# A two-layer transformer with a second block on eight cores: norms, attention probabilities and the weight split are reordered

## The diff under test

Five things. (1) Attention's queries, keys and values are computed from X as it is, turned with the gain; the root of the mean square is worked out meanwhile and put in as the scale with which ScalarE empties the banks. (2) In attention the exponential is written back into its bank, and VectorE reads the bank, scales it and writes at_probs; the score scale is folded into the head norm, two lows of heads move into the loop. (3) At the other norms VectorE scales two and a half tiles and ScalarE one and a half. (4) GpSimd begins the split of the second unit of four stages only after VectorE's part of the norm. (5) At the mixer TensorE picks the own rows of three tiles ahead of the transposes, in place of the products on constants, and those of the last tile behind them. The first warm-up has 12 products instead of 20.

```diff
+STAGE_UNITS = (0, 9 + 16 + 8, FFN1_UNIT, MIX_UNIT)
...
         def act_norm(a, at, src, dst, gain, toks=TT):
...
-            for t in range(toks // 2, toks):
-                last = nc.scalar.activation(dst[:, t, :], src[:, t, :], ACT.Copy, scale=stat[:, 12 + t:13 + t])
+            for t, c in ((2, slice(D // 2, D)), (3, slice(0, D))):
+                last = nc.scalar.activation(dst[:, t, c], src[:, t, c], ACT.Copy, scale=stat[:, 12 + t:13 + t])
...
         def dve_norm(v, ch, at, src, dst, gain, toks=TT):
...
-            for t in range(toks // 2):
-                last = nc.vector.tensor_scalar(dst[:, t, :], src[:, t, :], stat[:, 12 + t:13 + t], None, ALU.mult)
+            for t, c in ((0, slice(0, D)), (1, slice(0, D)), (2, slice(0, D // 2))):
+                last = nc.vector.tensor_scalar(dst[:, t, c], src[:, t, c], stat[:, 12 + t:13 + t], None, ALU.mult)
...
         def pe_attend(pe, at, H, KT, score, value, pbuf, pTbuf, between):
...
-                        pe.wait_ge(sc_exp, i - SC + 1)
+                        pe.wait_ge(sc_norm, i - SC + 1)
...
         def act_attend(a, at, H, KT, scale_of, pTbuf, between):
...
-                    if i >= SC:
-                        a.wait_ge(pt_bank, i - SC + 1)
-                    nc.scalar.activation(pbuf[:, i % SC, 0:n], PS[SC_BANKS[i % SC]][:, 0:n], ACT.Exp, bias=stat[:, 96 + i:97 + i],
+                    e = PS[SC_BANKS[i % SC]][:, 0:n]
+                    nc.scalar.activation(e, e, ACT.Exp, bias=stat[:, 96 + i:97 + i],
                                          scale=scale_of(i), accum_out=stat[:, 128 + i:129 + i]).then_inc(sc_exp, 1)
...
         def dve_attend(v, ch, at, H, KT, scale_of, pbuf, between):
...
-                    nc.vector.tensor_scalar(pbuf[:, j % SC, 0:n], pbuf[:, j % SC, 0:n], stat[:, 160 + j:161 + j], None,
+                    if j >= SC:
+                        v.wait_ge(pt_bank, j - SC + 1)
+                    nc.vector.tensor_scalar(pbuf[:, j % SC, 0:n], PS[SC_BANKS[j % SC]][:, 0:n], stat[:, 160 + j:161 + j], None,
                                             ALU.mult).then_inc(sc_norm, 1)
...
         def attn_pe(pe, at):
...
-            pe_norm(pe, at, XN)
+            pe.wait_ge(n_free, at.njob)
+            pe_transposes(pe, at, X)
             pe_n_pass(pe, at, hT_hi, hT_lo, KD, 2)
...
         def attn_act(a, ch, at):
...
-            act_norm(a, at, X, XN, lambda k: PR("norm_mix", 8 + k))
+            a.wait_ge(n_free, at.njob)
+            act_transposed(a, at, lambda k: PR("norm_mix", 8 + k))
+            act_square(TT - 1).then_inc(ss_ready, 1)
+            a.wait_ge(ms_ready, at.norm + 1)
+            nc.scalar.activation(stat[:, 8:12], stat[:, 4:8], ACT.Sqrt).then_inc(sd_ready, 1)
+            a.wait_ge(rs_ready, at.norm + 1)
+            at.norm += 1
...
-                nc.scalar.activation(qkv[:, t, blk * 512:blk * 512 + 512], PS[4 + t][:, :], ACT.Copy).then_inc(at_copy, 1)
-                nc.scalar.activation(qn[:, t, blk * 512:blk * 512 + heads * P], PS[4 + t][:, 0:heads * P], ACT.Square).then_inc(n_free, 1)
+                row_scale = stat[:, 12 + t:13 + t]
+                nc.scalar.activation(qkv[:, t, blk * 512:blk * 512 + 512], PS[4 + t][:, :], ACT.Copy, scale=row_scale).then_inc(at_copy, 1)
+                nc.scalar.activation(qn[:, t, blk * 512:blk * 512 + heads * P], PS[4 + t][:, 0:heads * P], ACT.Square,
+                                     scale=row_scale).then_inc(n_free, 1)
...
         def attn_dve(v, ch, at):
...
-            mean_squares(0, 32)
+            mean_squares(0, 32, AT_SCALE)
             low(range(2), AT_KV, lambda i: i)
             v.wait_ge(at_sd, 2)
             ch.link(nc.vector.reciprocal(at_rstd[:, 0:32], stat[:, 64:96]))
-            nc.vector.tensor_scalar(at_rstd[:, 48:80], at_rstd[:, 0:32], AT_SCALE, None, ALU.mult)
-            ch.link(nc.vector.tensor_scalar(at_rstd[:, 80:112], at_rstd[:, 0:32], -AT_SCALE, None, ALU.mult))
-            low(range(2, LATE), AT_KV + 2, lambda i: 2 + i)
 
             def late_heads(i):
+                if 2 <= i + 1 < LATE:
+                    low([i + 1], AT_KV + i + 1, lambda _: i + 1)
...
         def mixer_pe(pe, at, tp):
-            pe_norm(pe, at, XN)
-            pe.wait_ge(s_in, 64)
-
-            for nb in range(2):
-                for t in range(TT):
+
+            def own_rows_of(t):
+                for nb in range(2):
                     mm = nc.tensor.matmul(PS[4 + nb][0:HALO_N, :], sel[:, t, :], X[:, t, nb * 512:nb * 512 + 512],
                                           start=(t == 0), stop=(t == TT - 1))
-            mm.then_inc(ow_bank, 1)
+                return mm
+
+            pe.wait_ge(s_in, 64)
+            pe.wait_ge(n_free, at.njob - 1)
+            for t in range(TT - 1):
+                own_rows_of(t)
+            pe_normed(pe, at, XN)
+            pe.wait_ge(n_free, at.njob)
+            own_rows_of(TT - 1).then_inc(ow_bank, 1)
...
                 if u >= RING:
                     pool.wait_ge(w_used, u - RING + 1)
+                if u - 1 in STAGE_UNITS:
+                    pool.wait_ge(xn_ready, STAGE_UNITS.index(u - 1) + 1)
                 nc.gpsimd.tensor_tensor(w_hi[:, s, :], w_raw[:, s, :], zeros, ALU.add).then_inc(w_hi_done, 1)
...
-            pe_warm(pe, 20, w_hi[:, 0, 0:512], w_hi[:, 0, 0:P])
+            pe_warm(pe, 12, w_hi[:, 0, 0:512], w_hi[:, 0, 0:P])
```

More of the change, by code:

```diff
@@ L219, in build @@
             ("at_kT_lo", [P, AT_KV, S], F32R), ("at_tmp", [P, 1024]),
-            ("at_probs", [P, 4, S]), ("at_probs_T", [P, 2, TT, S]), ("at_rstd", [P, 112]), ("at_gain_turn", [P, 4, TT * 64]))
+            ("at_probs", [P, 4, S]), ("at_probs_T", [P, 2, TT, S]), ("at_rstd", [P, 48]), ("at_gain_turn", [P, 4, TT * 64]))
         sb("normed_place", [P, TT, D])
@@ L495, in dve_transposed, with act_square, act_added @@
                 at.tr += 1
-        def act_added(a, at, K, nbs, squares=XN):
+        def act_square(t):
+            return nc.scalar.activation(XN[:, t, :], X[:, t, :], ACT.Square, accum_out=stat[:, t:t + 1])
+        def act_added(a, at, K, nbs, tiles=TT):
             added = at.njob + (nbs - 1) * TT
@@ L503, in act_added @@
             nc.scalar.activation(stat[:, 191:192], zero[:, :], ACT.Sqrt)
-            for t in range(TT):
+            for t in range(tiles):
                 a.wait_ge(n_free, added + t + 1)
-                last = nc.scalar.activation(squares[:, t, :], X[:, t, :], ACT.Square, accum_out=stat[:, t:t + 1])
-            last.then_inc(ss_ready, 1)
+                last = act_square(t)
+            if tiles == TT:
+                last.then_inc(ss_ready, 1)
         def act_norm(a, at, src, dst, gain, toks=TT):
@@ L541, in pe_norm, with pe_normed @@
                 pe_warm(pe, WARM, cst[:, 0:512], ident)
+            pe_normed(pe, at, src, toks)
+        def pe_normed(pe, at, src, toks=TT):
             at.norm += 1
@@ L980, in ffn_act @@
                     n_advance(at, FF_GROUP, 2, TT)
-            act_added(a, at, FF_GROUP, 2)
+            act_added(a, at, FF_GROUP, 2, TT if layer else TT - 1)
         def ffn_dve(v, ch, at, layer):
@@ L1038, in pe_attend, with act_attend @@
             pe.wait_ge(oT_lo, H)
-        def act_attend(a, at, H, KT, scale_of, pbuf, pTbuf, between):
+        def act_attend(a, at, H, KT, scale_of, pTbuf, between):
             jobs = H * TT
@@ L1063, in act_attend, with dve_attend @@
                     nc.scalar.activation(hT_hi[:, h, :], PS[4 + h % 2][:, :], ACT.Copy).then_inc(oT_hi, 1)
-        def dve_attend(v, ch, at, H, KT, minus_scale_of, pbuf, between):
+        def dve_attend(v, ch, at, H, KT, scale_of, pbuf, between):
             jobs = H * TT
@@ L1073, in dve_attend @@
                     ch.link(nc.vector.reduce_max(stat[:, 64 + i:65 + i], PS[SC_BANKS[i % SC]][:, 0:n], AX_X))
-                    nc.vector.tensor_scalar(stat[:, 96 + i:97 + i], stat[:, 64 + i:65 + i], minus_scale_of(i), None, ALU.mult).then_inc(sc_max, 1)
+                    nc.vector.tensor_scalar(stat[:, 96 + i:97 + i], stat[:, 64 + i:65 + i], scale_of(i), -1.0, ALU.mult, ALU.mult).then_inc(sc_max, 1)
                 j = i - 1
@@ L1137, in at_turn_q, with at_row_scale @@
             return eng.tensor_tensor(o2, o2, tmp, ALU.add)
-        def at_row_scale(first):
-            return lambda i: at_rstd[:, first + 16 * (i // 16) + 4 * (i % TT) + (i // TT) % 4:][:, 0:1]
+        def at_row_scale(i):
+            return at_rstd[:, 16 * (i // 16) + 4 * (i % TT) + (i // TT) % 4:][:, 0:1]
         def at_high(j):
@@ L1228, in late_heads @@
                     turned([LATE + e], lambda i: late_bank(e))
-            act_attend(a, at, AT_H, TT, at_row_scale(48), at_pb, at_pT, late_heads)
+            act_attend(a, at, AT_H, TT, at_row_scale, at_pT, late_heads)
             ffn_load(a, 1)
@@ L1234, in attn_dve @@
         def attn_dve(v, ch, at):
-            dve_norm(v, ch, at, X, XN, lambda k: PR("norm_mix", 8 + k))
```

(14 more changed lines are left out.)

## The computation

```python
def rmsnorm(x, w):
    y = xf * lax.rsqrt(jnp.mean(xf * xf, axis=-1, keepdims=True) + NORM_EPS)
    return (y * w.astype(jnp.float32)).astype(x.dtype)
...
for i in range(DEPTH):                      # DEPTH = 2
    h = rmsnorm(x, norm_mix[i])
    x = x + (gla_mixer(h, ...) if i == 0 else attn_mixer(h, ...))
    x = x + conv_ffn(rmsnorm(x, norm_ffn[i]), ...)
...
def attn_mixer(h, w_qkv, q_norm, k_norm, w_out, cos, sin):   # 8 query heads, 2 key heads of 128
    proj = h @ w_qkv
    q = apply_rope(rmsnorm(q, q_norm).astype(jnp.float32), cos, sin).astype(h.dtype)
    k = apply_rope(rmsnorm(k, k_norm).astype(jnp.float32), cos, sin).astype(h.dtype)
    s = jnp.einsum('bkgqd,bksd->bkgqs', q_blk, k).astype(jnp.float32) * scale
    p = jax.nn.softmax(s, axis=-1).astype(v.dtype)
    return jnp.einsum('bkgqs,bksd->bkgqd', p, v)   # all heads, then @ w_out
...
# second block: parallel mixer (mLSTM and stick-breaking attention), cross-attention, PEER experts
```

## Baseline

| | |
|---|---|
| median of three runs | 1707.13 us (1687.24 to 1742.11) |
| the profiled execution's own time | 1680.97 us |
| its span, slowest core | 1679.2 us |
| granted TensorE clock, share of full speed, cores 0 to 7 | 0.948 to 0.935 |
| TensorE matmul busy | 1488.5 us, 89% |
| VectorE busy | 757.4 us, 45% |
| ScalarE busy | 429.3 us, 26% |
| GpSimd busy | 1029.6 us, 61% |
| chain that ended last, by engine | PE 79%, DVE 8%, issue 5%, POOL 3%, ACT 2% |

### Its profile

One profiled execution on the slowest core, in us unless ns is written; L12 is line 12 of the kernel. 1 busy time (PEld: TensorE's weight loads), 2 busy tenths in 40 slices (PEclk: granted clock), 3 DMA queues, 4 the chain that ended last, 5 costly groups with the idle time before them and its releaser, 6 DMA issues.

```text
span 1679.2 us, 17009 instructions; the slowest of 8 cores (1671.5 to 1679.2 us)
## 1 busy us (share of the span) xinstructions
PE 1488.5 (89%) x6708; PEld 1124.2 (67%) x6708; DVE 757.4 (45%) x1153; ACT 429.3 (26%) x749; POOL 1029.6 (61%) x543
## 2 busy tenths in 40 slices
PE   7999999999999999889999999999999998522545
PEld 5777877888888887756778888888766765300111
DVE  1044325663166414785255622663234521653554
ACT  3245514221022202275132200221233511200000
POOL 5777065888788876730767877888635410364663
PEclk9999999999999999999999999999999999865667
DMA  5233022333333332200353332333232379698997
GB/s 173 90 89 97 16 65 76 91 97 101 99 90 101 101 92 72 88 14 3 90 170 89 101 101 90 99 101 97 67 139 90 113 251 319 206 283 288 321 323 262
DMA packets 60288, 216.30 MB, mean 129 GB/s; under 512 B 7120, under 2 KB 8016, under 8 KB 59952
## 3 DMA queue, kind: packets, MB, share of 16 engines
q1 hardware_dynamic: 38880, 141.58, 27.4%
q0 software_dynamic: 18432, 67.12, 12.3%
q10 hardware_dynamic: 2896, 6.52, 1.3%
HBM read 214.79 MB, written 0.26 MB: 128 GB/s over the span
## 4 chain that ended last, share of the span: by engine, by line
PE 79%; DVE 8%; issue 5%; POOL 3%; ACT 2%; another core or an unknown queue 2%; DMA 1%; POOLq 0%; DVEq 0%; ACTq 0%
PE bank L384 35%; PE bank L425 30%; PE bank L1035 2%; PE bank L1357 2%; PE bank L1916 1%; DVE hT_lo L493 1%; PE bank L1027 1%; DVE XN L528 1%; PE bank L475 1%; PE bank L725 1%; POOL expert_rows_a L2102 1%; DMA expert_rows_b<-in_peer_v,ro_experts 1%; DMA w_raw<-in_peer_v,ro_experts 1%; PE bank L536 1%
## 5 line engine op out<-in xcount | busy, mean ns | idle before, releaser
L2162 POOL TENSOR_TENSOR w_hi<-w_raw,zero 128x1024 fp32r<-128x1024 f32 x202 | 385.5, 1908 | 434.3 <-PE bank L425 256.3
L2164 POOL TENSOR_TENSOR w_lo<-w_raw,w_hi 128x1024 fp32r<-128x1024 f32 x202 | 500.0, 2475 | 15.9
L384 PE MATMUL bank<-hT_hi,w_hi 128*128 128x512 f32 x848 | 331.7, 391 | 2.3 <-DVE hT_lo L493 2.3
L384 PE MATMUL bank<-hT_lo,w_hi 128*128 128x512 f32 x848 | 330.8, 390 | 0.0
L384 PE MATMUL bank<-hT_hi,w_lo 128*128 128x512 f32 x848 | 330.8, 390 | 0.0
L384 PEld LDWEIGHTS bank<-hT_hi,w_hi 128*128 128x128 f32 x848 | 159.7, 188 | 37.7 <-issue 4.0
L384 PEld LDWEIGHTS bank<-hT_lo,w_hi 128*128 128x128 f32 x848 | 159.8, 188 | 33.3 <-issue 0.2
L384 PEld LDWEIGHTS bank<-hT_hi,w_lo 128*128 128x128 f32 x848 | 159.8, 188 | 33.2
L425 PE MATMUL bank<-w_hi,hT_hi 128*128 128x512 f32 x416 | 164.0, 394 | 1.4 <-DVE hT_lo L1084 1.4
L425 PE MATMUL bank<-w_lo,hT_hi 128*128 128x512 f32 x416 | 162.4, 390 | 0.0
L425 PE MATMUL bank<-w_hi,hT_lo 128*128 128x512 f32 x416 | 162.4, 390 | 0.0
(11 more groups left out here) (427 smaller groups left out, 1964.0 us busy)
## 6 DMA issues: line engine op xcount, KB each, us to landing
w_raw<-in_weights SPq DMA_DIRECT2D x202, 512.0 KB, 3.5
tail_ring<-in_tail_weights SPq DMA_DIRECT2D x27, 512.0 KB, 6.7
hT_hi_spent<-in_tail_weights SPq DMA_DIRECT2D x10, 512.0 KB, 10.5
hT_lo_spent<-in_tail_weights SPq DMA_DIRECT2D x10, 512.0 KB, 10.5
w_raw<-in_tail_weights SPq DMA_DIRECT2D x9, 512.0 KB, 7.8
w_hi_spent<-in_tail_weights SPq DMA_DIRECT2D x7, 512.0 KB, 11.8
w_lo_spent<-in_tail_weights SPq DMA_DIRECT2D x5, 512.0 KB, 12.6
X<-in_x ACTq DMA_DIRECT2D x4, 512.0 KB, 8.1
```

What stands on the lines that cost most here:

```text
L384: mm = nc.tensor.matmul(bank[:, 0:n], w[:, s, k * P:(k + 1) * P], h[:, k, 0:n], start=(k == 0 and i == 0), stop=(k == KD - 1 and i == 2))
L2162: nc.gpsimd.tensor_tensor(w_hi[:, s, :], w_raw[:, s, :], zeros, ALU.add).then_inc(w_hi_done, 1)
L2164: nc.gpsimd.tensor_tensor(w_lo[:, s, :], w_raw[:, s, :], w_hi[:, s, :].bitcast(F32), ALU.subtract).then_inc(w_split, 1)
```

## Measured

Change in run time: -1.1%.

The change made the kernel faster by 1.1%: the ratio of its runs to the runs of the kernel before is 0.9886, with a 95% interval of 0.9862 to 0.9911, which is 19.2 us (15.0 to 23.3) of 1687.72. The medians of seven runs each are 1670.13 and 1687.72 us. The profiled execution took 1673.15 us, and its slowest core spans 1671.4 us.

A forecast was written before the change was run, and what follows sets the result against it. TensorE was taken to set the pace where the change acts, losing time only at the norms and attention's loop head. Gains of 4.8 + 2.2 + 0.8 + 6.1 + 3.5 = 17.4 us on 1707 were put at 1688 us, range 1660 to 1708.

The forecast's parts named there:

- The forecast gain of all parts together: Whole kernel: 4.8 + 2.2 + 0.8 + 6.1 + 3.5 = 17.4 us, 1.0% of 1707.
- Turning X instead of the scaled XN: Attention's norm: turning X needs only the last addition into X, so about 4.8 us go.
- With GpSimd's split held back: Feed-forward norms: VectorE needs about 1.95 us for two and a half tiles, which gives 1.1 us at each.
- the held units: Held weight units need 4.3 us each to be split, are wanted about 10 and 15 us later; TensorE should not wait.
- Picking the own rows of three tiles ahead of the transposes: Mixer's norm: 12 of 16 products replace 4.45 us of warming; 7.03 us behind the transposes shrink to 1.8; 6.1 us with XN.
- a sooner XN: Mixer's norm: XN comes some 0.8 us sooner, counted within the 6.1 us gained there.
- Normalising from a bank: Attention's loop: VectorE's normalising takes about 0.69 us, beside GpSimd or alone, instead of 1.54 and 0.49.
- Attention's loop: First six jobs come every 1.75 us instead of 2.5, two reads move back: about 4 us; 3.5 net.
- given back in the later jobs: Attention's later jobs, paced by TensorE at 2.04 us: VectorE's 1.53 becomes 1.73, so 0.5 us is lost.
- The start: Kernel start: the shorter warm-up gives 0.8 us.
- The strongest way to slower: VectorE paces the 32 jobs (6 us), held split starves TensorE at three boundaries (up to 8.6 us each): near 1722 us.
- starting level: Whole kernel: the time before the change was taken as 1707 us.

## Looking back

### Why the prediction was nearly right in its sum, and where it missed

The main cause of the outcome: at the norms and at the head of attention's loop TensorE waited for VectorE and ScalarE, or did work behind a wait that fits into it, and the change took 18.8 us out of these places, read as medians of eight cores. The largest piece is the picking of own rows at the mixer's norm: put back behind the transposes it costs 5.1 us, and added alone to the kernel before it gains 5.2 (17.45 to 12.29 us). The next are attention's products from X (4.9 us, of which 3.6 come back when XN is used with a held split), the head of the loop (4.4) and the held split, in which GpSimd leaves the next weight unit alone until VectorE has done its part of the norm (without the hold 1.7, 1.7 and 1.9 us are lost at three norms). The whole measured 19.2 us, with 15.0 to 23.3 as its interval. The pieces are shown in the stages alone; of the kernels with one part undone no whole time was firm enough to show its 1 to 5 us.

- The forecast gain of all parts together was 17.4 us, and the stages gave 18.8. It held because hardly anything was given back: outside the changed stretches the quickest cores took the same times before and after within 0.1 us, up to the last stage, where it was 1.0 us.
- Turning X instead of the scaled XN was to let attention's transposes start 4.8 us sooner: measured 4.9.
- With GpSimd's split held back, VectorE was to scale its two and a half tiles in 1.95 us, for 1.1 us at each feed-forward norm: measured 1.81 and 1.3. TensorE did not wait for the held units, as forecast. The run without the hold shows why two tiles had taken 3.08 us: there two and a half took 3.49 us with GpSimd's split beside them, and 1.81 with the hold. The Trainium skill (SBUF — State Buffer, "Who interferes with whom") says that GpSimd shares one port pair with VectorE, that an instruction in a two-port mode and GpSimd block each other whole, and that whoever issues first goes first; the traces agree, down to an operation on 128x4 that took 2.11 us instead of 0.17.
- Picking the own rows of three tiles ahead of the transposes, with a sooner XN, was to shorten the mixer's norm by 6.1 us: measured 6.0, from 5.1 to 5.2 for the order and 0.8 for XN. In the 0.8, which was forecast to the tenth, there is some luck: VectorE scales 1.2 us more quickly there (3.02 to 1.81), but it starts 0.35 us later behind TensorE's last useful product (3.19 us instead of 2.84), which was not forecast and which no run explains.
- Normalising from a bank was to take 0.69 us, like VectorE's additions of bank and SBUF. This term was mis-sized: it takes 0.75 in all 32 jobs.
- Attention's loop was to gain about 4 us at its head, less 0.5 in its later part, 3.5 in all. This term was the one furthest off: measured 4.4 in the median and 4.3 at the least values. Cores at full clock show its parts. The five intervals from the first normalising to the sixth shrank from 12.1 to 9.1 us, 3.0 us, where intervals shorter by the forecast 0.75 us would have given 3.75: they had been 2.4 us in the mean and not 2.5, and the first is still 2.3. The first normalising came 1.5 us sooner behind the pass ahead of it (29.2 instead of 30.65 us), by the work moved out of its way, to which the forecast gave no price of its own. The last products came 0.3 us sooner.
- Of this, 0.5 us was to be given back in the later jobs, since VectorE's operation is longer from a bank: measured 0.4 (51.2 to 51.6 us from the sixth normalising to the last). It was lost where the jobs catch up and VectorE sets their pace: the sixth, seventh and eighth normalising came 1.44 us apart before and 1.70 after. From the twelfth to the last, where the jobs came about every 2.0 us in both kernels, it was 40.3 us before and 40.2 after, so nothing was lost there.
- The two parts in the loop depend on each other, which the forecast did not see: put back one at a time, the SBUF probabilities cost 2.1 to 2.5 us and the work ahead of the loop 0.9, but the kernel before, which has both, takes 4.3 more.
- The start, forecast 0.8 us for a shorter warm-up: 1.0 measured. Before, on core 1, the warming ran on until the transposes at 18.1 us, 0.6 us after XN was there. In the changed kernel, on the slowest core, the transposes waited for the last of the input loads, which landed at 17.6 us, 0.15 us after XN, so the warm-up no longer sets this time. No run took this apart, and the loads' times differ from core to core and from run to run by more than the gain.
- The predicted time, 1688 us, is 18 us above the measured 1670. The step that failed is its starting level: three runs of the kernel before had a median of 1707.13 us, and 17.4 us were taken from that (which gives 1689.7 and was written as 1688). Seven runs have 1687.72, and the profiled execution already took 1680.97. The middle of three scattered runs was a poorer level than the profile. The stated range, 1660 to 1708, was wide enough to hold this.
- The strongest way to slower, VectorE pacing all 32 jobs and TensorE short of weights at three boundaries, did not come about: the later jobs lost 0.4 us in all, and no wait for a split shows at the boundaries.

Part of what the two profiles show is not the change. The second feed-forward was 1.6 us shorter after, yet it took 359.3 us also on four cores of the kernel before with the own rows moved, which runs the same code up to there. And the last stage was 9.7 us longer after in the median, with four cores whose clock was lower from about 1365 us on.

### What to carry to other kernels

Where TensorE fills a wait with products on constants, look for real work that needs only what is already there: 5.2 us were gained here in the kernel before without a change to any other engine. A scale for each row can be put in behind a product, so the norm's root need not stand ahead of the transposes. An engine that prepares operands far ahead of need should be held while another engine is on the path and shares its port. Where an operation on SBUF meets such a neighbour, reading 128x512 from a bank instead cost 0.26 us more than SBUF alone (0.75 against 0.49) and 0.8 less than SBUF beside GpSimd (1.56). Read stages, not whole times, when clocks scatter: at full clock the second feed-forward repeated within 0.06 us over kernels and cores, where whole runs differed by 20.

### What the runs showed of the hardware that was not expected

The granted clock stood at 0.81 for long stretches of work without a gap, in pairs of neighbouring cores. In the changed kernel's profiled run cores 2, 3, 6 and 7 had it from 1364 to 1369 us on, cores 0, 1, 4 and 5 not. The busy times of PE, PEld, DVE, ACT and POOL in the same stage on core 6 (first fence) and core 0 (second), with the granted clock third from the end:

```profile
1365.00:1430.00 65.00, 59.45 (x264) 32.24 (x260) 8.97 (x18) 7.98 (x18) 0.00 (x0) 0.79 0.91 296
```

```profile
1361.00:1426.00 65.00, 57.51 (x353) 34.14 (x355) 14.24 (x42) 11.41 (x24) 0.00 (x0) 1.00 0.91 308
```

Core 6 got 264 matmul rows into 65 us, core 0 353; both had gaps here and loads beside them. In dense work it looks like this, on core 0 of a kernel that differs from the changed one only in attention's loop. In this stage 528 products took 138.0 us instead of 120.0:

```profile
860.00:980.00 120.00, 120.00 (x459) 99.88 (x458) 52.83 (x57) 27.47 (x38) 81.49 (x39) 0.81 0.34 110
```

The value lies between the two levels of 1.2 and 2.4 GHz (0.5 and 1.0), and it is no mean of them as far as the profile resolves: six windows of 0.2 us in a row, from 900.0 to 901.2 us, each show 0.81. The products took 15% longer, less than the 23% that 1/0.81 would give; no run here shows why. It is the largest part of the noise in the whole times that these traces show: 22 us for one feed-forward (381.7 against 359.3), more than the change brings. The Trainium skill (TensorE: Matmul & The Clock Gate, "Seeing it yourself") tells of a limit on peak current that takes a whole die to 13/16 of the clock, which is 0.8125; the traces agree in the figure, but here two cores of a die had it while the other two kept the full clock. No run here shows current as its cause.

The lower level at the head of attention's loop cost almost nothing. On core 1 of the changed kernel TensorE idled for 2.6 us after the first scores, and the clock then stood at 0.5 (1.2 GHz) from 712 to 714 us. This core lost 1.7 us' worth of clock there and took 91.68 us; cores 2 and 3 lost none and took 91.67 and 91.66. VectorE sets the pace in that stretch, so the loop's gain is not one of the clock.

ScalarE's emptying of a bank took 0.69 us with a scale for each row and 0.60 without. The Trainium skill (ScalarE: Activation LUTs, "What ACT_TABLE_LOAD costs") puts about 93 ns on each such operand; the trace agrees. It cost nothing here: 0.60 or 0.69, attention's first two passes took 47.37 us at their least.
